# A ring of five buffer pairs, refilled and waited for by halves

## The diff under test

Each of the ten buffers gets its own semaphore, half_full, in place of one for each pair. From the second round of the ring on, every chunk is loaded as two transfers of 2 MB, each issued when its own half is free; the first w_gate_up chunk of the last expert too. TensorE waits for each half ahead of the matmuls on it. The first round and the parts of the last chunks are loaded as before.

```diff
--- before.py
+++ after.py
@@ -238,7 +238,7 @@
         bgu_hi, bgu_split = sem("bgu_hi"), sem("bgu_split")
         ws_in, bgu_in, bdown_in = sem("ws_in"), sem("bgu_in"), sem("bdown_in")
         ring_full = [sem(f"ring_full{n}") for n in range(RING)]
-        pair_full = [sem(f"pair_full{n}") for n in range(PAIRS)]
+        half_full = [sem(f"half_full{n}") for n in range(RING)]
         LAST_PARTS = [(0, 0, 4), (0, 4, 8), (1, 0, 4), (1, 4, 6), (1, 6, 8)]
         last_full = [sem(f"last_full{n}") for n in range(len(LAST_PARTS))]
         up_tail, down_tail = ([sem(f"{n}_tail{half}") for half in range(m)] for n, m in (("up", 2), ("down", 3)))
@@ -310,8 +310,8 @@
 
         def chunk_fills(turn, m):
             if isinstance(turn, int) and turn == 0 and m < PAIRS:
-                return 32
-            return turn * (16 * TURN * PER_EXPERT // PAIRS) + 16 * (m // PAIRS + 3)
+                return 16
+            return turn * (16 * TURN * PER_EXPERT // PAIRS) + 16 * (m // PAIRS + 1)
 
         def up_src(e, k):
             return w_gate_up[0, e][k * 4 * P:(k + 1) * 4 * P, :].rearrange("(p c) n -> p (c n)", p=P)
@@ -453,7 +453,7 @@
             def fill_half(b):
                 buffer_left(b)
                 a = slice(CHUNK * (b % 2), CHUNK * (b % 2 + 1))
-                sp.dma_start(pair(b // 2)[:, a], src_early(ORDER.index(b // 2))[:, a]).then_inc(pair_full[b // 2], 16)
+                sp.dma_start(pair(b // 2)[:, a], src_early(ORDER.index(b // 2))[:, a]).then_inc(half_full[b], 16)
 
             for n in (*range(1, EARLY), NFRONT - 1, *range(EARLY, NFRONT - 1)):
                 src, c = front[n]
@@ -487,23 +487,19 @@
             for b in HALF_ORDER:
                 fill_half(b)
 
-            def second_round(m):
+            def half_loads(m, src, freed):
                 b = chunk_buffer(m)
                 for half in range(2):
-                    sp.wait_ge(ring_free, 2 * (m - PAIRS) + half + 1)
+                    sp.wait_ge(ring_free, freed + half + 1)
                     a = slice(CHUNK * half, CHUNK * (half + 1))
-                    sp.dma_start(pair(b)[:, a], src_early(m)[:, a]).then_inc(pair_full[b], 16)
+                    sp.dma_start(pair(b)[:, a], src[:, a]).then_inc(half_full[2 * b + half], 16)
 
             def loads_of(turn, r):
                 e = turn * TURN + r
                 for k in range(PER_EXPERT):
                     m = chunk_at(r, k)
-                    if isinstance(turn, int) and turn == 0 and m < 2 * PAIRS:
-                        if m >= PAIRS:
-                            second_round(m)
-                        continue
-                    sp.wait_ge(ring_free, turn * (2 * TURN * PER_EXPERT) + 2 * (m - PAIRS + 1))
-                    sp.dma_start(pair(chunk_buffer(m)), src_at(e, k)).then_inc(pair_full[chunk_buffer(m)], 16)
+                    if not (isinstance(turn, int) and turn == 0 and m < PAIRS):
+                        half_loads(m, src_at(e, k), turn * (2 * TURN * PER_EXPERT) + 2 * (m - PAIRS))
 
             TURNS = (E - 2) // TURN
             for r in range(1, TURN + 1):
@@ -511,8 +507,7 @@
             with sp.Fori(1, TURNS) as turn:
                 for r in range(1, TURN + 1):
                     loads_of(turn, r)
-            sp.wait_ge(ring_free, 2 * (chunk_at(E - 1, 0) - PAIRS + 1))
-            sp.dma_start(pair(chunk_buffer(chunk_at(1, 0))), up_src(E - 1, 0)).then_inc(pair_full[chunk_buffer(chunk_at(1, 0))], 16)
+            half_loads(chunk_at(E - 1, 0), up_src(E - 1, 0), 2 * (chunk_at(E - 1, 0) - PAIRS))
             for half in range(2):
                 a = slice(CHUNK * half, CHUNK * (half + 1))
                 sp.wait_ge(ring_free, 2 * (chunk_at(E - 1, 1) - PAIRS) + half + 1)
@@ -1164,8 +1159,8 @@
                     else:
                         pe.wait_ge(xg_out, e + 1)
                     m = chunk_at(r, k) if not (isinstance(e, int) and e == 0) else k
-                    pe.wait_ge(pair_full[chunk_buffer(m)], chunk_fills(turn, m))
                     for half in range(2):
+                        pe.wait_ge(half_full[2 * chunk_buffer(m) + half], chunk_fills(turn, m))
                         up_mms(k, half, chunk_buffer(m)).then_inc(ring_free, 1)
                     if k == 0 and between:
                         between()
@@ -1298,8 +1293,8 @@
                     pe_expert(turn, r)
             TURNS = (E - 2) // TURN
             pe.wait_ge(xg_out, E)
-            pe.wait_ge(pair_full[chunk_buffer(chunk_at(1, 0))], chunk_fills(TURNS, chunk_at(1, 0)))
             for half in range(2):
+                pe.wait_ge(half_full[2 * chunk_buffer(chunk_at(1, 0)) + half], chunk_fills(TURNS, chunk_at(1, 0)))
                 up_mms(0, half, chunk_buffer(chunk_at(1, 0))).then_inc(ring_free, 1)
             scatter_back(E - 3, 0, (E - 3) % TURN)
             for half in range(2):
```

## What the kernel has to compute

```python
def moe_ffn(h, w_router, b_router, w_gate_up, b_gate_up, w_down, b_down):
    logits = (xt @ w_router + b_router).astype(jnp.float32)
    top_logit, top_e = lax.top_k(logits, TOP_K)
    top_w = jax.nn.softmax(top_logit, axis=-1)
    ...
        w1 = lax.dynamic_index_in_dim(w_gate_up, e, 0, keepdims=False)
        w2 = lax.dynamic_index_in_dim(w_down, e, 0, keepdims=False)
        return swiglu_clamped(xb @ w1 + b1) @ w2 + b2
```

## The kernel as it stood

| what | before |
|---|---|
| time, median of 3 | 1168.61 us |
| the profiled execution: its own time, its span | 1170.27 us, 1168.5 us |
| TensorE matmuls busy | 1120.8 us (96%) |
| VectorE, ScalarE, GpSimd busy | 405.4, 243.3, 33.8 us |
| bytes read from HBM, mean rate over the span | 447.78 MB, 384 GB/s |
| chain of waits that ended last | PE 58%, DMA 38% |
| TensorE waiting for w_gate_up chunks, from 250 us on | 33.7 us, 31 times |
| transfers of 4 MB, median from issue to landing | 38.8 to 40.1 us |

### Profiler output for the unedited kernel

How to read it: one execution, slowest core, us unless ns; L and a number is a source line. 1 busy time by engine, 2 the same in 40 slices (tenths; PEclk the granted TensorE clock), 3 DMA queues, 4 the chain that set the end, 5 groups by cost and what they waited for, 6 DMA issues and landing times.

```text
span 1168.5 us, 13000 instructions
## 1 busy us (share of the span) xinstructions
PE 1120.8 (96%) x5295; PEld 524.8 (45%) x5295; DVE 405.4 (35%) x624; ACT 243.3 (21%) x421; POOL 33.8 (3%) x44
## 2 busy tenths in 40 slices
PE   8999999999999999999999999999999999999997
PEld 7888788863333333333333333333333333333333
DVE  5766655751233222222222222222222222222223
ACT  6757566451011001000000000000000000000000
POOL 1001330200000000000000000000000000000000
PEclk9999999999999999999999999999999999999999
DMA  9653357789999999999999999999999999999996
GB/s 369 231 216 144 144 214 302 290 360 404 387 434 430 430 432 431 429 431 432 434 431 431 431 431 433 433 432 432 432 433 433 431 431 432 431 432 434 431 422 242
DMA packets 22750, 449.27 MB, mean 384 GB/s; under 512 B 2848, under 2 KB 4000, under 8 KB 6080
## 3 DMA queue, kind: packets, MB, share of 16 engines
q1 hardware_dynamic: 22576, 448.82, 91.1%
q10 hardware_dynamic: 144, 0.02, 0.0%
HBM read 447.78 MB, written 1.05 MB: 384 GB/s over the span
## 4 chain that ended last, share of the span: by engine, by line
PE 58%; DMA 38%; DVE 1%; ACT 1%; issue 1%; SPq 0%; DVEq 0%
DMA ring_b<-in_w_gate_up 27%; PE psum L1111 20%; PE psum L926 15%; PE psum L1127 11%; DMA ring_a<-in_w_gate_up 7%; DMA ring_b<-in_w_down_l 4%; PE psum L1082 3%; PE psum L1148 2%; DMA ring_a<-in_w_in_p 1%; PE psum L1088 1%; PE psum L1100 1%; PE psum L899 1%; PE psum L1093 1%; ACT stage_r L605 1%; PE psum L1119 1%
## 5 line engine op out<-in xcount | busy, mean ns | idle before, releaser
L1111 PE MATMUL psum<-ring_b,buffers 128*64 128x512 f32 x1632 | 371.7, 609 | 26.1 <-DMA ring_b<-in_w_gate_up 25.5
L1111 PEld LDWEIGHTS psum<-ring_b,buffers 128*64 128x64 f32 x1632 | 123.0, 139 | 250.2 <-issue 239.3
L1127 PE MATMUL psum<-ring_b,buffers 128*64 128x512 f32 x800 | 177.4, 595 | 0.7 <-DMA ring_b<-in_w_down_p 0.7
L1661 DVE SCALAR_TENSOR_TENSOR x_sb<-psum,wgt,x_sb 128x1024 f32<-128x1024 f32 x62 | 78.7, 1270 | 216.8 <-PE psum L1148 216.8
L926 PE MATMUL psum<-stage_r,model_r 128*128 128x512 f32 x576 | 139.1, 396 | 1.3 <-DVE stage_r L1438 1.0
L831 ACT ACTIVATE buffers<-buffers 128x512 f32<-128x512 f32 x32 | 20.1, 630 | 530.8 <-DVE buffers L1653 530.8
L926 PEld LDWEIGHTS psum<-stage_r,model_r 128*128 128x128 f32 x576 | 106.8, 188 | 26.5 <-issue 2.8
L1438 DVE TENSOR_TENSOR stage_r<-ring_a,stage_r 128x1024 fp32r<-128x1024 f32 x71 | 88.7, 1267 | 42.3 <-ACT stage_r L605 42.2
L1111 PE MATMUL psum<-ring_a,buffers 128*64 128x512 f32 x416 | 95.5, 613 | 8.2 <-DMA ring_a<-in_w_gate_up 8.2
L1127 PEld LDWEIGHTS psum<-ring_b,buffers 128*64 128x64 f32 x800 | 55.3, 137 | 104.5 <-issue 104.5
L1653 DVE TENSOR_SCALAR buffers<-psum 128x512 f32<-128x512 f32 x32 | 22.1, 691 | 216.5 <-PE psum L1111 216.5
(11 more groups left out here) (197 smaller groups left out, 710.6 us busy)
## 6 DMA issues: line engine op xcount, KB each, us to landing
ring_b<-in_w_gate_up SPq DMA_DIRECT2D x43, 4096.0 KB, 39.5
ring_b<-in_w_down_p SPq DMA_DIRECT2D x23, 4096.0 KB, 40.0
ring_a<-in_w_gate_up SPq DMA_DIRECT2D x12, 4096.0 KB, 38.8
ring_b<-in_w_gate_up SPq DMA_DIRECT2D x16, 2048.0 KB, 10.7
ring_a<-in_w_in_p SPq DMA_DIRECT2D x11, 2048.0 KB, 7.7
ring_a<-in_w_down_p SPq DMA_DIRECT2D x5, 4096.0 KB, 40.1
ring_a<-in_w_br_p SPq DMA_DIRECT2D x3, 2048.0 KB, 8.2
ring_b<-in_w_down_p SPq DMA_DIRECT2D x3, 2048.0 KB, 10.0
```

The lines of the kernel that those rows point to most:

```text
L1111: last = mm(bank[SLOTS * side:SLOTS * (side + 1), :], xg[:, x_chunk(kc):x_chunk(kc) + SLOTS], w[:, c, col + 512 * side:col + 512 * (side + ...
L1127: last = mm(ps_y[SLOTS * half:SLOTS * (half + 1), :], hT_sb[:, P * c + SLOTS * k:P * c + SLOTS * (k + 1)], w[:, c, 512 * half:512 * (half ...
L1661: v.scalar_tensor_tensor(x3[:, t, :], src, wgt[:, bass.ds(e + E * t, 1)], x3[:, t, :], ALU.mult, ALU.add).then_inc(summed, 1)
```

## Measured

Run time stayed within half a per cent, up by 0.43%.

| what | before | after |
|---|---|---|
| time, median | 1168.60 us (6 runs, 1167.97 to 1169.36) | 1173.26 us (6 runs, 1172.87 to 1173.93) |
| the profiled execution: its own time, its span | 1170.27, 1168.5 us | 1173.60, 1171.9 us |
| TensorE matmuls busy | 1120.8 us | 1113.5 us |
| TensorE waiting for w_gate_up, from 250 us on | 33.7 us, 31 times | 43.0 us, 56 times |
| longest of these waits | 2.1 us | 1.2 us |

The changed kernel is slower: the ratio of its time to that of before is 1.0043, with a 95% interval of 1.0032 to 1.0053, which is 3.7 to 6.2 us. The medians differ by 4.7 us. The profiled execution of before was 1.7 us above its own median, so the two spans show less of the loss (3.4 us) than the medians.

What follows compares the result with a forecast made beforehand. The prediction took the weight stream as the bound from about 265 to 1153 us; minus 1.0 us for the filled gap and 0.6 us charged for the rate gave 1168.2 us, between 1166.2 and 1175 us.

Steps and rivals of the forecast that it cites:

- the weight stream is the bound: From about 265 to about 1153 us the weight stream bounds the kernel: DMA engines' share 1.00, 432 GB/s between 350 and 1110 us.
- waits for half a pair cut the waits in two and don't remove them: In the steady stretch TensorE starts up to 4.85 us sooner after a landing, but the following half still must land.
- the gap in the stream at 314 us is filled: From 314 to 318 us, at 328 GB/s, the first 2 MB issued some 3.5 us earlier adds 0.42 MB, gaining 1.0 us.
- nothing behind the last landing changes: At the end nothing new is split; waits of 0.67 and 0.30 us and the 15 us behind 1153.48 us stay.
- the rate holds: 2 MB transfers moved 430 GB/s against 432, over 348 MB 3.7 us if real; given small weight, 0.6 us.
- The way to the other side: Shorter rows cost the engines more: 427 GB/s, 815 us in place of 806, end at 1178 us; slower had chance 0.30.

## Afterwards

### Why the prediction was wrong

The main cause of the measured loss is the length of the rows that the DMA engines move. The kernel is bound by its weight stream from about 265 us on, the change cuts each partition's run of 32 KB in two of 16 KB, and each row more costs its engine 9 to 10 ns. With the 4 MB transfers, waits and issues of the kernel before, but read in rows of 16 KB (half of them from another place in HBM), the kernel took 1175.3 us where before took 1168.8. With rows of 32 KB and 83 transfers more (each transfer of 4 MB as two, of the even and of the odd partitions), it took 1168.8 us where before took 1168.3.

Step by step:

- That the weight stream is the bound: right. The DMA engines were busy for a share of 1.00 at 432 GB/s before and of 1.01 at 428 GB/s after, and the end moved with the last landing (the last wait for weights ended at 1153.5 us before, at 1156.4 after). TensorE took 26.6 us for an expert of which the stream needs 29.1 (12.6 MB at 432 GB/s); it used up the lead of the loads first and began to wait for them at about 573 us.
- That waits for half a pair cut the waits in two and don't remove them: right. 31 waits for w_gate_up became 56, and the longest fell from 2.1 to 1.2 us. Their sum rose from 33.7 to 43.0 us, as the stream was slower and TensorE kept its higher clock (granted share 1.00 in the steady stretch, 0.98 before). The clock was not foreseen, and it is worth nothing here, since the stream sets the end.
- That the gap in the stream at 314 us is filled, worth 1.0 us: right by the traces. The rate in those 4 us rose from 328 to 430 GB/s, the first half was issued 3.8 us earlier (3.4 us without the lead that the changed kernel had already), and from 310 to 350 us the stream moved 0.54 MB more, 1.2 us. The times alone do not tell so small a gain apart.
- That nothing behind the last landing changes: right within half a microsecond; from the last wait for weights to the end of the span it was 15.0 us before and 15.5 after.
- That the rate holds, with 0.6 us charged in case it doesn't: this is the step that failed. The term was sized at 3.7 us from 430 against 432 GB/s, and then weighed down, because the share of 1.01 showed no idle engine. That was a false reading: a cost of each row is spent inside the packets (some 13 ns of a packet's recorded time) and shows as a busy engine. With short rows alone the term measured 6.5 us. The 430 came from 20 us of a stream in short rows; the same view from 266 to 290 us gives the 2 MB transfers 434 GB/s in one kernel and 429 in the other, though both load by halves there. So a stretch that short is uncertain by about 1%, which is more than the difference of 0.5% that it was to settle.
- The sum with the measured term: 1168.6 - 1.0 + 6.5 = 1174.1 us, against 1173.3 measured. The forecast was 1168.2 us, a gain of 0.4 us, with most weight on a time within 0.2% of before; the kernel lost 4.7 us. The way to the other side that the prediction named, shorter rows that cost the engines more, is the one that happened: it was sized at 9 us, for 427 GB/s and an end at 1178 us, and measured 6.5 us, at 428. That end lay outside the predicted range of 1166.2 to 1175 us, so it is partly luck that the measured time lies inside.

The Trainium skill bears on this. Its page DMA: Bandwidth & Descriptors, section "Why small descriptors are slow (HBM only)", tells of a fixed overhead of each packet inside a DMA engine, with a descriptor of 256 bytes as its example. The trace agrees in kind: 9 to 10 ns for each row added when rows of 32 KB become rows of 16 or 8 KB, small against the 1.22 us of a 32 KB row, but unhidden when nothing else limits the stream.

The Trainium skill, page DMA: Bandwidth & Descriptors, section "Anatomy of one DMA — SWDGE (gpsimd) path", which is about transfers that GpSimd issues, calls the semaphore write at the end of a transfer "essentially free". Here, on SyncE's queue, the trace agrees: 83 more transfers, each with its tiny packet on every engine, cost 0.5 us or nothing. The same section of the Trainium skill gives each transfer a fixed cost of about 2 us, by which 83 more would be some 166 us if nothing overlapped (an estimate from that figure). That does not show here: a 4 MB transfer lands 39.5 us after its issue where the stream needs 9.7 us for it, so there are always several in the queue.

Other causes are ruled out by runs. Issuing or waiting by halves: with both halves issued and waited for together the loss stayed (1174.3 us). The stride of the reads: with each half in one block of HBM it stayed (1174.0 us). Why an engine spends these nanoseconds on a row no run shows, nor whether it is the reading or the writing side.

### What to carry to other kernels

Where a stream of weights is the bound and the queue never runs dry, the length of the contiguous row of each partition is a cost (9 to 10 ns for each row more on its engine), and the number of transfers is next to none: 83 more cost 0.5 us, and 1.8 us at most. So cut a transfer finer if a shallow queue asks for it, but not along the row. Cut over partitions then, and so that each part holds partitions below and above 64: even and odd moved 432 GB/s, low and high 214. A busy share of 1.00 is not a proof of full rate: compare bytes in equal time, over hundreds of microseconds, and count the packets of each size.

### What the runs showed of the hardware

- Rate by row length, over 760 us of a full queue: 432 GB/s with 32 KB rows, 428 with 16 KB, 422 with 8 KB, all with the engines' share at 1.00 to 1.01. The mean recorded time of a packet was 1,217, 615 and 314 ns.
- Transfers into partitions 0 to 63 or 64 to 127 alone, in turn on one queue, ran at half the rate: 214 GB/s, and the kernel took 2015 us. The same bytes and rows as even and odd partitions moved at 432 GB/s, and the kernel took 1168.8 us. The Trainium skill, page SBUF — State Buffer, section "Door 1: The DMA port swizzle", says that one bit of the partition's number, the one that is worth 64, picks which port of a pair is used, so that one half of the partitions reaches half of the ports; the trace agrees, 214 being half of 432 within 1%.
- TensorE's granted clock: with waits of up to 2.1 us it was 0.98 of full over the steady stretch, and 16 matmuls behind a wait of 2.04 us took 5.35 us instead of 3.65. Not every such wait was followed by slow matmuls: behind 8 of the 11 waits of 1.9 to 2.1 us the next 32 took 8.8 us, behind the other three 7.1, and from 930 to 1000 us, where these three lie, the clock was 1.00. With the same work and no wait over 1.2 us it was 1.00 over the whole stretch.
